# Second norm of blocks 0 and 1: from the gate stretch to the recurrent-output stretch

**Trace summary.** The page is one execution under the profiler, slowest core; times in us unless marked ns, Lnnn a source line. Parts: engine busy times, 40 slices in busy tenths (PEclk is TensorE's granted clock), DMA queues, the critical chain, the costliest instruction groups (busy, mean ns, idle before and its releaser), DMA issues.

```text
span 1124.6 us, 14215 instructions; the slowest of 8 cores (1122.9 to 1124.6 us)
## 1 busy us (share of the span) xinstructions
PE 996.1 (89%) x4880; PEld 449.7 (40%) x4880; DVE 546.2 (49%) x669; ACT 482.7 (43%) x687; POOL 201.7 (18%) x154
## 2 busy tenths in 40 slices
PE   1377899989998987699898999999999999999995
PEld 0132434444444443244343444444444444444442
DVE  4656534677976886535574764122412241224123
ACT  3457255568677877821514345211320132023201
POOL 2000012156346424613334001000000000000000
PEclk9997989999999998999999999999999999999998
DMA  9953301443444221494315977960120012001201
GB/s 218 237 112 125 59 5 16 69 64 59 67 67 71 52 47 19 64 178 148 129 74 127 197 137 144 180 140 0 76 76 1 1 75 76 1 1 75 76 1 75
DMA packets 20918, 93.80 MB, mean 83 GB/s; under 512 B 2417, under 2 KB 5105, under 8 KB 13810
## 3 DMA queue, kind: packets, MB, share of 16 engines
q0 software_dynamic: 12960, 45.09, 24.7%
q1 hardware_dynamic: 7890, 47.81, 12.0%
HBM read 121.20 MB, written 16.78 MB: 123 GB/s over the span
## 4 chain that ended last, share of the span: by engine, by line
PE 82%; DMA 5%; DVE 5%; issue 4%; ACT 3%; POOL 1%; DVEq 0%; SPq 0%; ACTq 0%; POOLq 0%
PE bank L567 20%; PE bank L552 20%; PE bank L374 6%; PE bank L472 5%; PE bank L456 5%; PE bank L498 5%; PE bank L527 5%; PE bank L514 4%; DMA wf<-win 4%; PE bank L441 3%; PE bank L359 3%; PE bank L386 2%; PE bank L423 1%; PE bank L464 1%; PE bank L416 1%
## 5 line engine op out<-in xcount | busy, mean ns | idle before, releaser
L552 PE MATMUL bank<-hT,w_s 128*128 128x512 bf16 x1024 | 222.3, 379 | 0.0
L567 PE MATMUL bank<-hid,w_s 128*128 128x512 bf16 x1024 | 221.7, 379 | 0.0
L552 PEld LDWEIGHTS bank<-hT,w_s 128*128 128x128 bf16 x1024 | 100.2, 98 | 122.2 <-issue 2.3
L567 PEld LDWEIGHTS bank<-hid,w_s 128*128 128x128 bf16 x1024 | 100.2, 98 | 120.8
L835 ACT ACTIVATE hid<-bank 128x512 bf16<-128x512 f32 x128 | 76.3, 596 | 133.3 <-PE bank L552 133.2
L1141 DVE TENSOR_TENSOR hid<-hid 128x512 bf16<-128x512 bf16 x128 | 53.6, 425 | 141.4 <-ACT hid L835 141.3
L1327 POOL TENSOR_TENSOR thr<-aa 128x2304 f32<-128x2304 f32 x16 | 66.7, 4170 | 54.7 <-ACT aa L763 54.7
L472 PE MATMUL bank<-hT,wy 128*128 128x512 bf16 x256 | 63.0, 392 | 9.1 <-ACT yt L786 8.8
L374 PE MATMUL bank<-hT,wx 128*128 128x512 bf16 x256 | 59.7, 387 | 7.5 <-DVE uxp L1018 7.5
L498 PE MATMUL bank<-hT,wg_s 128*128 128x512 bf16 x256 | 59.8, 395 | 6.3 <-ACT g L801 6.3
L456 PE MATMUL bank<-hT,wg_s 128*128 128x512 bf16 x256 | 59.8, 379 | 4.1 <-ACT g2b L781 2.7
(11 more groups left out here) (143 smaller groups left out, 1283.9 us busy)
## 6 DMA issues: line engine op xcount, KB each, us to landing
w_s<-w POOLq DMA_DIRECT2D x16, 1024.0 KB, 21.3
xb<-x SPq DMA_DIRECT2D x4, 2048.0 KB, 16.1
wmb_s<-wmb POOLq DMA_DIRECT2D x16, 512.0 KB, 6.4
xp<-x SPq DMA_DIRECT2D x8, 1024.0 KB, 8.7
x_scr<-xp SPq DMA_DIRECT2D x8, 1024.0 KB, 7.9
wma<-wma POOLq DMA_DIRECT2D x4, 1024.0 KB, 20.3
x2a<-x_scr SPq DMA_DIRECT2D x4, 1024.0 KB, 6.5
x2b<-x_scr SPq DMA_DIRECT2D x4, 1024.0 KB, 9.1
```

What stands on the lines that cost most here:

```text
L552: ins = e.matmul(banks[W1B[i % 4]][:], lhsT=w1[:, ff, k, :], rhs=hT[:, b, k, :], start=k == 0, stop=k == 7)
L567: ins = e.matmul(banks[W2B[i % 3]][:], lhsT=w2[:, j, f, :], rhs=hid[:, f, :], start=f == 0, stop=f == 31)
```

**Timings so far.**

| | before |
|---|---|
| median of 3 runs | 1126.39 us |
| profiled execution, its own time | 1126.24 us |
| its span on the slowest core | 1124.6 us |
| TensorE matmuls busy | 996.1 us (89%) |
| VectorE busy | 546.2 us (49%) |
| ScalarE busy | 482.7 us (43%) |
| granted TensorE clock, mean of each core | 0.971 |
| chain that ended last: TensorE / VectorE / ScalarE | 82% / 5% / 3% |

**Computes.**

```python
y_a = (y_lru * jax.nn.gelu(uy)) @ w_lru_out
y_b = fourier_mix(uf) @ w_f_out
g = jax.nn.sigmoid(ug)
merged = g[..., :D_MODEL] * y_a + g[..., D_MODEL:] * y_b
x = x + gt1 * (merged @ w_out)
x = x + gt2 * sq_relu_mlp(modulate(rms_norm(x, g_mlp[i]), sh2, sc2), w1[i], w2[i])
```

**Modification.**

`sum2` of blocks 0 and 1 goes from group 2 of the gate to the start of the next recurrent output. On ScalarE the norm and all eight `modulate2` of a block follow the whole gate instead of alternating with its tanhs. On VectorE the eight `normalise2` no longer run as one piece after the residual: five go between the merges of the next block from group 3 on, and three between that merge and its residual. Block 2 keeps its place.

```diff
@@ PE
         def gate1(b):
             for dc in range(8):
                 i = 8 * b + dc
-                if b >= 2 and dc == 2:
-                    sum2(b - 2)
...
         def lru_out(b):
             for dc in range(8):
                 i = 8 * b + dc
-                if b == 3 and dc == 2:
-                    sum2(2)
+                if b > 0 and dc == (2 if b == 3 else 0):
+                    sum2(b - 1)
@@ ACT
         def gate1(b):
             for dc in range(8):
                 i = 8 * b + dc
-                if b >= 2 and dc == 2:
-                    norm2(b - 2)
-                if b >= 2 and dc >= 2:
-                    modulate2(b - 2, dc - 2)
...
-        squares2(0)
-        gate1(2)
-        modulate2(0, 6)
-        modulate2(0, 7)
-        squares2(1)
-        gate1(3)
-        modulate2(1, 6)
-        modulate2(1, 7)
-        squares2(2)
-        norm2(2)
-        for k in range(8):
-            modulate2(2, k)
+        for b in range(3):
+            squares2(b)
+            if b < 2:
+                gate1(b + 2)
+            norm2(b)
+            for k in range(8):
+                modulate2(b, k)
@@ DVE
         def merge(b):
             for dc in range(8):
                 i = 8 * b + dc
-                if b == 3 and dc >= 3:
-                    normalise2(2, dc - 3)
+                if b > 0 and dc >= 3:
+                    normalise2(b - 1, dc - 3)
...
-        def norm2(b):
-            for k in range(8):
-                normalise2(b, k)
...
-        merge(0)
-        residual(0)
-        norm2(0)
-        merge(1)
-        residual(1)
-        norm2(1)
-        merge(2)
-        residual(2)
-        merge(3)
-        for k in range(5, 8):
-            normalise2(2, k)
-        residual(3)
+        for b in range(4):
+            merge(b)
+            if b > 0:
+                for k in range(5, 8):
+                    normalise2(b - 1, k)
+            residual(b)
```

**Estimate beforehand.** Where the change acts, the tensor engine was taken to bound the kernel. Gates save 10.3 us net of the sum, interleaving gives back 2.0, net 8.3: 1126.4 - 8.3 = 1118.1 us, range 1115.8 to 1121.2.

**Effect.** New time over old: 0.9952, so close to no change.

The changed kernel takes 1121.55 us (median of 6, 1120.67 to 1122.11), the kernel before 1126.84 us beside it: a ratio of 0.9952, 95% interval 0.9939 to 0.9966. It is faster, by 5.3 us instead of the 8.3 that were forecast, and lies just above the stated range (1115.8 to 1121.2). One of the six runs of the kernel before (1283.57 us; without it the median is 1126.58) and, in the experiment with all three edits, two of five runs and six of seven of the kernel before beside them fell in a slower state of the chip: no ratio counts them, and no time of that experiment.

What follows compares the result with a forecast made beforehand.

Steps and rivals of the forecast that it cites:

- The main cause: Two gate stretches: taking the norm's chain out cuts 19.94 and 19.73 us to 13.81, saving 10.3 us net of the sum.
- the rest of the excess: Two gate stretches: excess beyond the 6.3 us of waits is the lowered clock behind the stall, granted clock 0.91.
- the gross saving of 10.3 us: Two gate stretches, net of the moved sum: 5.27 and 5.06 us saved, together 10.3 us, all on the path.
- The sum of the norm: Start of the next recurrent output: the moved sum costs 0.86 us there and causes no other wait.
- each gate stretch should fall to 13.81 us: Both gate stretches carrying an earlier block's second norm: from 19.94 and 19.73 us to 13.81 us each.
- the price of interleaving, 2.0 us: Output projections of blocks 1 and 2: become like block 3's 15.38 us, costing 0.62 + 1.37 = 2.0 us.
- The way to be slower that was named: Up projection: later normalise delays its first weights, a wait of some 12 us, about 1130 us; held unlikely, slower 0.03.

Runs made afterwards that it cites:

- the experiment with all three edits: Changed kernel with early unused tanh, GpSimd additions to block 3 and norm products of blocks 0 and 1 cut to 64 columns: 1115.74 us, kernel before 1126.66 us.
- the short products alone: Changed kernel with the second norm's product of blocks 0 and 1 taken over 64 of 512 columns: 1118.01 us (one run).

**Why the prediction was right in direction and too high in size.**

The forecast, in short: each of the two gate stretches (64 matmuls of a block's gate) falls to 13.81 us, which, net of 0.86 us for the norm's sum, saves 10.3 us; interleaving the norm's products with the merge gives 2.0 us back; net 8.3 us. Measured were 5.3 us. The saving was right but for one term, and two costs had been put at nothing: a load of the tanh table at the start of block 3's gate (1.10 us) and GpSimd's additions beside block 2's recurrent output (1.38 us).

**The main cause, as forecast.** Moving the second norm out of two gate stretches shortened them, with the norm's sum counted in, from 20.20 and 19.71 us to 14.67 and 15.77 us (means of eight cores). The matmuls had stood still for 3.1 and 3.2 us in the two gates (core 0), because the scalar engine had to load the table for logarithm and exponential, run them, and load the tanh table again (1.28 us for each load) before the next tanh could free a PSUM bank. The forecast counted this chain without naming the loads. That it was mostly these loads is shown by the kernel before with both functions replaced by plain copies: the norm's chain stayed in the gate, the waits of both gates fell from 6.3 to 1.5 us, and the kernel took 1118.69 us against 1126.95. Behind the standstill in block 2's gate (core 0) the granted clock was 0.68 and then 0.60 of full speed (2.4 GHz) over 4.7 us; in the middle of them, from 551.2 to 554.2 us, it was 0.50, the lower of its two levels (1.2 GHz); behind one of 1.04 us it stayed at 1.00. The forecast put the rest of the excess, beyond 6.3 us of waiting, down to this clock, and that is right: on core 0 the matmuls were busy 16.77 and 16.52 us in the two gates, against 14.67 at full clock, 4.0 us in all. With the tanh table loaded early, GpSimd's additions to block 3 cut to 64 of 512 columns and the norm's products of blocks 0 and 1 cut likewise, both gates took 14.67 us, 10.57 us less than before, and the kernel 1115.74 us: the gross saving of 10.3 us that was forecast is there.

**The sum of the norm costs its own 0.86 us in the new place.** Right: the gate of block 2 and the sum behind it take 14.67 us, 13.81 + 0.86.

**What fails: "each gate stretch should fall to 13.81 us".** True for block 2, not for block 3, whose gate took 15.77 us with its sum. The forecast took the gate to be free once the norm had left it; but the norm leaves the scalar engine with the table of logarithm and exponential, and the next tanh, at the start of block 3's gate, has to load its own. The load stands between the last square of block 1 and that tanh, and the two PSUM banks of the gate don't cover it: 1.10 us. With one early, unused tanh ahead, this gate fell from 15.77 to 14.67 us. Of the five loads in this region, four of them in the two gates, the change left three: two for the logarithm, now off the path, and this one for the tanh, at a gate's edge.

The Trainium skill (ScalarE: Activation LUTs, section What ACT_TABLE_LOAD costs) gives about 1283 ns for the load and 1380 ns more for a drain. The traces agree with the first, 1.28 us, and don't show the second: the load starts within 0.03 us of the end of the function before it, and the next one within 0.02 us of the end of the load. So 1.28 us, and not 2.66, is the price that counted here.

**What fails: the price of interleaving, 2.0 us.** The forecast took block 3, which already interleaved products and merges, as the pattern: a projection of 15.38 us. For block 1 this held exactly (15.38 us); so did it for block 2 once GpSimd was out of the way. For block 2 the pattern lacked a neighbour. GpSimd adds a position table to each block. Its additions to block 3 follow a load that starts after block 1's residual; with the gate behind that residual 3.9 us shorter, they now fall beside block 2's output (595.6 to 605.2 us on core 0, the output starts at 596.5); before, six of their ten microseconds had fallen beside the gate. There they hold up VectorE, which has no slack left in an output with interleaved products (a merge step with its product takes 1.80 us, the matmuls of a step 1.73): the product took 1.75 us instead of 0.69, the merge addition 1.34 instead of 0.42. Cost: 0.98 us in the output and 0.40 us in the projection behind it. With the additions cut to 64 of 512 columns alone, both were gone, on all cores: output 13.81 us, projection 15.38. How much a core lost depended on how the two engines fell together: the output took from 13.82 to 15.38 us on the eight cores.

The Trainium skill (SBUF — State Buffer, section Who interferes with whom) says that a VectorE instruction with two inputs in SBUF contends with a GpSimd instruction that reads SBUF, and that one with at most one such input, outside the modes that use two ports, does not. The traces agree: products and additions with two SBUF inputs were drawn out, while the merge's product, whose second input is in PSUM, took 0.67 to 0.69 us beside the same additions. On all eight cores of the changed kernel, from 500 to 660 us, none of the 511 such products and additions that ran beside no addition of GpSimd took over 0.70 us; beside one they took up to 1.76 us.

**The sum again.** Saved in the two gates: 5.53 + 3.94 us. Lost: 0.88 us in projection 1, 0.98 in output 2, 1.78 in projection 2. Net 5.8 us in this region in the profiled executions (means of eight cores), 5.3 in the medians of the kernel. Of the 2.5 us between this net and the 8.3 forecast, 1.10 are the tanh table and 1.38 GpSimd. The products on VectorE, forecast at 2.0 us and measured at 0.88 + 1.38 = 2.26, remain the largest loss: with them cut to an eighth, both projections took 14.14 us. That these parts add up so closely is in part luck: the forecast read core 0, where block 2's gate was 0.26 us shorter and block 1's projection 0.26 us longer than in the mean of the cores, and the two cancel.

**The way to be slower that was named, a wait of some 12 us for late up-projection weights, did not happen.** No matmul of the up projection waits for a transfer. A remainder of 0.6 us, by which the MLP was longer in the one profiled execution of the changed kernel (460.58 against 459.94 us), is not explained; in three of the four kernels built from it, it was 459.85 to 460.03, in the fourth, with the short products alone, 460.64.

**What to carry to other kernels.**

When a chain that switches activation tables is moved, follow the table to the next function that needs the old one: the switch back can land at the edge of another stretch, and one unused call of one column in an idle place moves it away. When a stretch is taken as the pattern for another, list all engines that run beside it, the ones off the path too; shortening one stretch shifts what loads and helper engines overlap with. And count the slack of an engine before work is interleaved into it: a merge step with its product took 1.80 us in the trace, against 13.81 / 8 = 1.73 us of matmuls, so that a disturbance of 2 us in this stretch became a wait of the matmuls.

**What was not expected of the hardware.**

One GpSimd addition over 512 columns (about 1.2 us each) drew out single VectorE instructions by 0.9 to 1.1 us, and only those with both inputs in on-chip memory outside PSUM. A standstill of 3.2 us in the matmuls was followed by 4.7 us at a mean granted clock of 0.60 to 0.68, and one of 1.04 us by none.
